# Small products of the last two inverse levels placed in two partition groups of their bank

### What is the reference?

```python
low = jnp.where(strict, jnp.einsum('nbhid,nbhjd->nbhij', kb, kc) * decay, 0.0)
amat = low + jnp.eye(c, dtype=low.dtype)
rhs = jnp.concatenate([vc * bc[..., None], kb * jnp.exp(G)[..., None]], axis=-1)
sol = lax.linalg.triangular_solve(amat, rhs, left_side=True, lower=True, unit_diagonal=True)
```

### What was edited?

The results of neighbouring tiles go to partitions 0 to 63 and 64 to 127 in turn (`mm4c`). At level 32 the products of one tile's two blocks go to different partitions, and `P` becomes eight products of 32x32 in place of four of 64x64. The copies and subtractions read from the new places: at level 64 each becomes two, over two tiles each. The planner's costs of these steps are set anew, which also changes the order in which it places steps.

```diff
@@ -914,10 +914,10 @@
 
 w_before = {(u, tg, b): (u - (tg == 0), (tg - 1) % 4, b) if u + tg and b < 64 else None
             for u in range(8) for tg in range(4) for b in LEVELS}
-LV_PE = {(16, 'W'): 0.6, (16, 'R'): 0.72, (16, 'P'): 0.85, (32, 'W'): 0.62, (32, 'R'): 0.37, (32, 'P'): 0.62,
-         (64, 'W'): 0.61, (64, 'P'): 0.61}
+LV_PE = {(16, 'W'): 0.6, (16, 'R'): 0.72, (16, 'P'): 0.85, (32, 'W'): 0.42, (32, 'R'): 0.37, (32, 'P'): 0.4,
+         (64, 'W'): 0.4, (64, 'P'): 0.4}
 LV_DVE = {(16, 'W'): 0.45, (16, 'R'): 0.36, (16, 'P'): 0.43, (32, 'W'): 0.6, (32, 'R'): 0.28, (32, 'P'): 0.6,
-          (64, 'W'): 0.42, (64, 'P'): 0.45}
+          (64, 'W'): 0.55, (64, 'P'): 0.6}
 
 
 def make_order():
@@ -1388,8 +1388,13 @@
                 ins = pe.matmul(out, lh[j], rh[j], start=True, stop=True)
             put(ins, *what)
 
-        def odd(x, c):
-            return x.rearrange("p (k a c) -> p k a c", a=2, c=c)[:, :, 1, :]
+        def mm4c(what, lh, rh):
+
+            b = bank(PSR, *what)
+            for j in range(4):
+                p = 64 * (j % 2)
+                ins = pe.matmul(b[p:p + 64, 64 * j:64 * j + 64], lh[j], rh[j], start=True, stop=True)
+            put(ins, *what)
 
         def cwt():
             pe.wait_ge(*C.at('setup_rows'))
@@ -1550,22 +1555,27 @@
                     bk = bank(PSR, 'lv', u, tg, b, 'W')
                     for j in range(4):
                         for i in (0, 64):
-                            ins = pe.matmul(bk[0:32, 64 * j + i // 2:64 * j + i // 2 + 32], nt[j][:, 32 + i:64 + i],
+                            ins = pe.matmul(bk[32 + i:64 + i, 64 * j + i // 2:64 * j + i // 2 + 32], nt[j][:, 32 + i:64 + i],
                                             rb[j][:, i:i + 32], start=True, stop=True)
                     put(ins, 'lv', u, tg, b, 'W')
                 else:
                     pe.wait_ge(*C.at('lv', u, tg, 32, 'R'))
-                    mm4p(('lv', u, tg, b, 'W'), [x[:, 64:128] for x in nt], [x[:, 0:64] for x in rb], 64, 64)
+                    mm4c(('lv', u, tg, b, 'W'), [x[:, 64:128] for x in nt], [x[:, 0:64] for x in rb])
             elif what == 'R':
                 pe.wait_ge(*C.at('lv', u, tg, b, 'W'))
                 pe.wait_ge(*C.at('pb', u, tg))
                 mm4p(('lv', u, tg, b, 'R'), [x[:, 32:64] for x in pb], [x[:, 0:32] for x in wn], 32, 32)
             elif b == 32:
-                mm4p(('lv', u, tg, b, 'P'), wn, [odd(x, 32) for x in pb], 64, 64)
+                bk = bank(PSR, 'lv', u, tg, b, 'P')
+                for j in range(4):
+                    for i in (0, 64):
+                        ins = pe.matmul(bk[i:i + 32, 64 * j + i // 2:64 * j + i // 2 + 32], wn[j][:, i // 2:i // 2 + 32],
+                                        pb[j][:, 32 + i:64 + i], start=True, stop=True)
+                put(ins, 'lv', u, tg, b, 'P')
             else:
                 pe.wait_ge(*C.at('lv', u, tg, b, 'W'))
                 pe.wait_ge(*C.at('lv', u, tg, 32, 'P'))
-                mm4p(('lv', u, tg, b, 'P'), [x[:, 64:128] for x in rb], [x[:, 64:128] for x in pb], 64, 64)
+                mm4c(('lv', u, tg, b, 'P'), [x[:, 64:128] for x in rb], [x[:, 64:128] for x in pb])
 
         def um(u, tg):
             pe.wait_ge(*C.at('vt', u, tg))
@@ -2713,12 +2723,14 @@
                 if b == 32:
                     dve.wait_ge(*C.at('wn0'))
                     wn = v3(WN, 4)
-                    done(dve.tensor_copy(wn[32:64, :, 0:32], sm[0:32, :, 0:32]), 'lv0', u, tg, b, what)
-                    done(dve.tensor_copy(wn[96:128, :, 32:64], sm[0:32, :, 32:64]), 'lv', u, tg, b, what)
+                    done(dve.tensor_copy(wn[32:64, :, 0:32], sm[32:64, :, 0:32]), 'lv0', u, tg, b, what)
+                    done(dve.tensor_copy(wn[96:128, :, 32:64], sm[96:128, :, 32:64]), 'lv', u, tg, b, what)
                 else:
 
                     dve.wait_ge(*C.at('lv', u, tg, 32, 'R'))
-                    done(dve.tensor_copy(rb[64:128, :, 64:128], sm[0:64, :, 0:64]), 'lv', u, tg, b, what)
+                    for j in (0, 1):
+                        done(dve.tensor_copy(rb[64:128, j::2, 64:128], sm[64 * j:64 * j + 64, j::2, 0:64]),
+                             'lv' if j else 'lv0', u, tg, b, what)
                 return
 
             if b == 64:
@@ -2729,10 +2741,11 @@
             elif b == 32:
                 for i in (0, 1):
                     e = pb[64 * i:64 * i + 32, :, 64 * i + 32:64 * i + 64]
-                    tt(e, e, sm[32 * i:32 * i + 32, :, 32 * i:32 * i + 32], ALU.subtract, 'lv' if i else 'lv0', u, tg, b, what)
+                    tt(e, e, sm[64 * i:64 * i + 32, :, 32 * i:32 * i + 32], ALU.subtract, 'lv' if i else 'lv0', u, tg, b, what)
             else:
-                e = pb[0:64, :, 64:128]
-                tt(e, e, sm[0:64, :, 0:64], ALU.subtract, 'lv', u, tg, b, what)
+                for j in (0, 1):
+                    e = pb[0:64, j::2, 64:128]
+                    tt(e, e, sm[64 * j:64 * j + 64, j::2, 0:64], ALU.subtract, 'lv' if j else 'lv0', u, tg, b, what)
 
         def x(u, t):
             if t % 4 == 0:
```

### What did one profiled run look like?

The page is one execution under the profiler, slowest core; times in us unless marked ns, Lnnn a source line. Parts: engine busy times, 40 slices in busy tenths (PEclk is TensorE's granted clock), DMA queues, the critical chain, the costliest instruction groups (busy, mean ns, idle before and its releaser), DMA issues.

```text
span 2718.7 us, 55438 instructions; the slowest of 8 cores (2685.6 to 2718.7 us)
## 1 busy us (share of the span) xinstructions
PE 2504.5 (92%) x18335; PEld 1665.1 (61%) x18459; DVE 1468.1 (54%) x3057; ACT 936.2 (34%) x2428; POOL 396.0 (15%) x338
## 2 busy tenths in 40 slices
PE   5778889999998979999887999999999999999997
PEld 4557777877876767777675545454445445444543
DVE  5766787778776648778556325413431442244135
ACT  5763566666664535545322103000000000000004
POOL 2111211211211111201221000110111101101102
PEclk8998999999998989999778999999999999999999
DMA  9744544545544476544678956674486368546733
GB/s 230 162 63 77 97 78 63 100 80 92 88 88 65 51 73 79 68 57 75 180 220 215 201 106 98 78 87 48 54 93 78 35 75 94 61 49 78 87 38 140
DMA packets 568017, 258.21 MB, mean 95 GB/s; under 512 B 406809, under 2 KB 538805, under 8 KB 564026
## 3 DMA queue, kind: packets, MB, share of 16 engines
q0 software_dynamic: 307152, 105.00, 35.9%
q1 hardware_dynamic: 260446, 148.60, 23.1%
q10 hardware_dynamic: 144, 1.05, 0.1%
HBM read 306.74 MB, written 52.86 MB: 132 GB/s over the span
## 4 chain that ended last, share of the span: by engine, by line
PE 78%; DVE 8%; DMA 6%; issue 4%; SPq 2%; ACT 2%; POOL 1%; DVEq 0%; ACTq 0%; POOLq 0%
PE pb L1870 13%; PE pb L1874 13%; PE pb L1883 12%; PE pb L1433 11%; PE pb L1849 5%; PE pb L1467 4%; PE pb L1378 3%; DMA w<-w_in 3%; PE pb L1372 2%; PE pb L1388 2%; SPq L3283 2%; DVE t L2433 1%; PE pb L1732 1%; PE pb L1592 1%; PE pb L1586 1%
## 5 line engine op out<-in xcount | busy, mean ns | idle before, releaser
L1433 PE MATMUL pb<-hT,w 128*128 128x348 bf16 (+1 forms) x2976 | 500.1, 316 | 18.8 <-DMA w<-w_in 5.9
L2433 DVE TENSOR_TENSOR fft<-sil,pb 128x512 bf16<-128x512 f32 x132 | 73.2, 555 | 606.9 <-PE pb L1874 606.9
L1433 PEld LDWEIGHTS pb<-hT,w 128*128 128x128 bf16 x2976 | 290.7, 99 | 160.5 <-issue 22.7
L2407 ACT ACTIVATE sil<-pb 128x512 f32<-128x512 f32 x132 | 64.8, 491 | 928.9 <-PE pb L1870 928.9
L1874 PE MATMUL pb<-h2t,wu 128*128 128x512 bf16 (+1 forms) x2069 | 362.5, 325 | 2.3
L1870 PE MATMUL pb<-h2t,wg 128*128 128x512 bf16 (+1 forms) x2077 | 361.7, 325 | 2.0 <-issue 0.2
L1883 PE MATMUL pb<-wd,fft 128*128 128x512 bf16 x1551 | 342.3, 379 | 2.7 <-DVE x L2433 1.0
L2433 DVE TENSOR_TENSOR x<-x,pb 128x512 f32<-128x512 f32 x396 | 269.8, 687 | 70.4 <-PE pb L1883 70.1
L1870 PEld LDWEIGHTS pb<-h2t,wg 128*128 128x128 bf16 x2112 | 179.7, 98 | 169.0 <-issue 1.3
L1874 PEld LDWEIGHTS pb<-h2t,wu 128*128 128x128 bf16 x2112 | 178.9, 98 | 166.1
L1883 PEld LDWEIGHTS pb<-wd,fft 128*128 128x128 bf16 x1584 | 154.5, 98 | 185.7 <-issue 1.9
(11 more groups left out here) (400 smaller groups left out, 3725.3 us busy)
## 6 DMA issues: line engine op xcount, KB each, us to landing
w<-w_in POOLq DMA_DIRECT2D x52, 512.0 KB, 8.6
wg<-w_gate POOLq DMA_DIRECT2D x44, 512.0 KB, 7.2
wu<-w_up POOLq DMA_DIRECT2D x44, 512.0 KB, 10.3
wd<-w_down POOLq DMA_DIRECT2D x11, 2048.0 KB, 21.0
xs<-xin SPq DMA_DIRECT2D x17, 1024.0 KB, 8.4
xs<-xin SPq DMA_DIRECT2D x36, 256.0 KB, 4.0
y<-yb SPq DMA_DIRECT2D x9, 1024.0 KB, 4.1
gbc<-GRd SPq DMA_DIRECT2D x32, 256.0 KB, 4.4
```

The source lines that it names most:

```text
L1433: ins = pe.matmul(b[:, 0:n + 4], W3[:, kc, :], hT3[:, kc, t0:t0 + n + 4], start=(kc == 0), stop=(kc == 15))
L2407: done(act.activation(SIL[c % 2][:, 0:n], PS8.of('gate', fb, ci)[:, 0:n], AF.Silu), 'gate', fb, ci)
L2433: done(dve.tensor_tensor(out, a, b, op), *what)
```

### What were the times without the change?

| | us |
|---|---|
| median of 3 runs | 2720.86 |
| lowest and highest | 2706.28, 2730.46 |
| the profiled execution's own time | 2720.33 |
| its span, slowest core (core 6) | 2718.7 |
| spans of the 8 cores | 2685.6 to 2718.7 |
| TensorE busy (PE) | 2504.5 (92%) |
| VectorE busy (DVE) | 1468.1 (54%) |
| ScalarE busy (ACT) | 936.2 (34%) |

### What was expected?

The prediction took TensorE to bound the gated-delta units: 26 us saved by overlap less 3 us for split copies gives 23 us, shaded to 19 us: 2702 us, 8 times in 10 between 2680 and 2728 us.

### Faster or slower?

Slower: a run takes 0.71% more time than it did.

The changed kernel is slower: 2736.01 us median against 2717.02 us of the kernel before, 22 runs each; ratio 1.0071, 95% interval 1.0052 to 1.0090, that is 19 us (0.0071 x 2717). The page of the changed kernel is of one of its fastest executions, 2723.48 us, only 3 us above the profiled one of before, so the whole loss at the end can't be read from this pair.

The account below looks back on a forecast made before the run.

Parts of the forecast that it names:

- TensorE bounds the stage of the change: Eight gated-delta units, first third of the run: TensorE busy 283 and 278 of 300 us, so its savings reach the end.
- Products that write to different partition groups would overlap: Four sets per group, 32 groups, 78 us of TensorE: full overlap saves 39 us, a third expected, 26 us; overlap 0.75 likely.
- The split copies would cost VectorE 10 us and the end 3 us: Single 418 ns copy becomes two near 284 ns: 0.15 us more, twice per group, 10 us; 3 us counted in the chain.
- The net of these, 23 us, shaded to 19 us: Whole kernel: 26 - 3 = 23 us less, shaded for reordering and cores waiting on other things to 19 us: 2702 us.
- The plan also orders the work by the new costs, which may move a few us either way: Order of steps in the plan: the new costs change it, expected to move a few us either way.
- The forecast's way to the other side: Products do not overlap, split copies lengthen the chain and the new order places dense work worse: 2732 us.

### Why was the prediction wrong: the overlap was worth what was said, the new order cost more?

The forecast was 2702 us, 19 us faster, within 2680 to 2728. Measured were 2736 us, 19 us slower (ratio 1.0071). The main cause of the outcome is the order of the steps. The change also rewrites the costs by which the kernel's planner orders all engines, and with those new costs alone, no product or copy changed, the kernel before became slower by a ratio of 1.0123 (1.0096 to 1.0151), some 33 us.

- TensorE bounds the stage of the change, and what is taken off it comes off the end almost one for one: right in kind, too high in size. With the order of before kept, the changed products made the kernel 19 us faster (0.9929, 0.9905 to 0.9953), of 30 us taken off TensorE: two thirds.
- Products that write to different partition groups would overlap and save about a third of 78 us, 26 us: right, somewhat low. A set of products fell from 0.61 to 0.38 us from start to start, 30 us in all.
- The split copies would cost VectorE 10 us and the end 3 us: right for VectorE, whose mean busy time rose from 1467 to 1478 us with the changed products in the old order. The 3 us at the end are not shown. A kernel with the level-64 copies and subtractions split but all results left at partition 0 gave a ratio of 1.000 (0.9973 to 1.0027), and there VectorE was busy only 3 us longer.
- The net of these, 23 us, shaded to 19 us: the change without its new planner costs took 2697.8 us, 19 us less. That the figures meet is in part luck: the saving on TensorE was 30 us and not 26, and 11 us of it did not come through, not 7.
- "The plan also orders the work by the new costs, which may move a few us either way": this step failed. It was a term of 33 to 38 us, larger than the whole gain. Rows of the old order can't size it, but the planner could have warned: its own model, given the costs of before, ends the new order 14 us behind the old one (1496.5 and 1482.6 us). Given the new costs it has the new order 3 us ahead, so it is a warning and not a measure. The forecast's way to the other side asked for no overlap and a worse order together, 2732 us; a worse order was enough, even with full overlap.

How wide that spread is was measured too. The kernel before, with 0.02 us added to four of the planner's costs, of 0.61 and 0.62 us, and nothing else, took 1.0106 times as long (1.0036 to 1.0175). The changed kernel with 0.02 us taken off the new values of these four took 2696.6 us in the one execution that can be compared, some 40 us less than the changed kernel, with identical products. So the new costs need not give a poor order, and they were not far off: 0.38 us is what a set takes now, and 0.40 and 0.42 us were set. Of three new orders, all drawn from nearly the same plan, two were poor and one as good as the old one.

In the changed kernel's order TensorE idles 81 us of the gated-delta stage on core 5, against 60 us in the old order with the same products, and its mean granted clock there is 0.94 against 0.97. From the first to the last update of the state the stage takes 739 us against 690; 21 us of the 49 are this idle time, and the other 28 are TensorE's busy time (658 against 630 us). Not all of that is lost: the stretch holds 2% more records (6627 against 6470), work that the old order does outside of it. The good third order has as many in its stretch (6623) and is busy for 645 us at a clock of 0.96, so an estimate is 15 us of more work and 13 us of slower work. The end of the stage tells the same: averaged over the eight cores, the last update comes at 951 us in the changed kernel and at 917 us with the same products in the old order, 35 us of the 38. One wait shows how. An engine works through its list in order; the planner had put the transposition of a finished group's output ahead of other work on TensorE, and its last step on VectorE behind a block inverse there, which itself had waited 3.7 us for a transfer. TensorE stood for 9.9 us. The kernel before with the order alone changed has the same wait, 9.2 us; in the old order all waits of this kind together are 2 us. The other 12 us of idle time are spread: the waits in the serial chain of state updates are 47 us against 43, the rest are single waits of a few us, and they were not traced one by one. Nor was it tried to move that one transposition, so its own share of the 38 us is an inference from the trace.

### What carries over to other kernels?

Where a list scheduler derives the order of all engines from a table of costs, a change of a step and the new cost of that step are two changes; time them apart, the step first with the old order. Judge such a change over several draws of the order (costs moved by a few per cent), since draws here lay some 30 to 40 us apart, one and a half to two times the gain sought. A planner that has a model of the time can first be asked to time the new order with the old costs. Small products that share a bank are worth placing in different partition groups, even where the copies behind them have to be split.

### What did the runs show of the hardware?

Two 64-column f32 products in different partition groups overlap only in part: a set of four took 0.38 us in place of 0.61, a factor of 1.6 and not 2. The eight 32-column products of `32 W`, placed in two groups, gained the same, 0.62 to 0.38 us. A PSUM copy of 64 partitions by 256 elements took VectorE 0.42 us. Split into two of 128 elements it took 0.48 us where both read partitions 0 to 63, and 0.61 us where one read 0 to 63 and the other 64 to 127, so where the halves lie cost more than the split.

The granted clock followed the idle time: 0.76 of full speed over 530 to 566 us, where TensorE had stood for 5.4 and 9.9 us, a mean between the two levels of 1.2 and 2.4 GHz. Right behind the 5.4 us it was 0.50, the lower level; behind the 9.9 us it was 0.56 for 4 us. The Trainium skill, "TensorE: Matmul & The Clock Gate", Part 1: The HAM clock gate, describes a gate that lowers the clock of an idling TensorE, and the trace agrees. So a wait here costs more than its length: the transposition of `mixg` behind the 9.9 us took 1.09 us, and 0.60 us later in the same execution.

```profile
628.64 0.60 PE L1372 MATMUL pb<-id,mixg 128*128 128x128 f32 x4
```
